# LayerNorm sums taken as the conv leaves PSUM, in place of matmuls over the stored conv output

**Trace summary.** One profiled execution on the slowest core, in us unless ns is written; L12 is line 12 of the kernel. 1 busy time (PEld: TensorE's weight loads), 2 busy tenths in 40 slices (PEclk: granted clock), 3 DMA queues, 4 the chain that ended last, 5 costly groups with the idle time before them and its releaser, 6 DMA issues.

```text
span 2570.9 us, 39452 instructions; the slowest of 8 cores (2560.6 to 2570.9 us)
## 1 busy us (share of the span) xinstructions
PE 2433.5 (95%) x12678; PEld 1121.5 (44%) x12678; DVE 1382.7 (54%) x2099; ACT 1047.4 (41%) x1647; POOL 699.8 (27%) x726
## 2 busy tenths in 40 slices
PE   6999999799999999999989999999999999999998
PEld 3545444344444444444434444444444444444443
DVE  4541111467634666565744444777777777742222
ACT  2213333355543555555542222555555555521111
POOL 4422344322202030303053332233443333310000
PEclk9999999899999999999979999999999999999999
DMA  8743664311212312121265554123232112254652
GB/s 200 197 115 95 144 139 116 96 63 63 66 41 50 50 42 50 42 50 42 57 143 154 161 161 138 42 67 82 68 82 58 50 50 66 74 173 158 195 194 100
DMA packets 180375, 252.82 MB, mean 98 GB/s; under 512 B 57040, under 2 KB 137040, under 8 KB 175952
## 3 DMA queue, kind: packets, MB, share of 16 engines
q1 hardware_dynamic: 161936, 208.35, 26.9%
q0 software_dynamic: 18240, 41.95, 10.2%
HBM read 196.79 MB, written 95.42 MB: 114 GB/s over the span
## 4 chain that ended last, share of the span: by engine, by line
PE 43%; ACT 9%; issue 8%; DVE 7%; POOL 2%; ACTq 0%; DVEq 0%; POOLq 0%
PE ps L37 37%; ACT cv L1476 4%; PE ps L955 3%; DVE cv L1483 3%; DVE ca L1483 2%; ACT ca L1464 2%; POOL ab L1404 2%; PE ps L938 1%; ACT rl L1009 1%; ACT pT L1035 1%; DVE osum L1072 1%; PE ps L127 1%; ACT c0v L1476 0%; PE ps L933 0%; DVE c0a L1483 0%
## 5 line engine op out<-in xcount | busy, mean ns | idle before, releaser
L37 PE MATMUL ps<-t_uT,wuv 128*128 128x512 bf16 x1408 | 332.3, 379 | 20.8 <-DVE cv L1483 9.0
L37 PE MATMUL ps<-t_uT,wua 128*128 128x512 bf16 x1408 | 332.6, 379 | 0.7 <-DVE hT L1292 0.7
L1404 POOL TENSOR_TENSOR ab<-sa,cv 128x512 bf16<-128x512 f32 x154 | 195.8, 1271 | 407.1 <-DVE cv L1483 360.8
L37 PE MATMUL ps<-wd,actt 128*128 128x512 bf16 x1280 | 288.0, 380 | 3.3 <-DVE ca L1483 3.3
L1483 DVE SCALAR_TENSOR_TENSOR cv<-ps,t_vecs,cv 128x512 f32<-128x512 f32 (+1 forms) x352 | 218.3, 662 | 125.3 <-ACT cv L1476 125.3
L37 PEld LDWEIGHTS ps<-t_uT,wuv 128*128 128x128 bf16 x1408 | 129.8, 97 | 210.3 <-issue 71.1
L1483 DVE SCALAR_TENSOR_TENSOR ca<-ps,t_vecs,ca 128x512 f32<-128x512 f32 (+1 forms) x352 | 217.1, 658 | 0.3 <-ACT ca L1464 0.3
L1035 ACT ACTIVATE pT<-ps 128x1024 bf16<-128x1024 f32 (+1 forms) x192 | 179.8, 949 | 91.4 <-PE ps L938 81.8
L1441 ACT ACTIVATE sa<-ca 128x512 f32<-128x512 f32 x154 | 97.1, 630 | 291.7 <-DVE ca L1483 169.5
L37 PEld LDWEIGHTS ps<-t_uT,wua 128*128 128x128 bf16 x1408 | 137.4, 98 | 166.8 <-issue 5.8
L37 PE MATMUL ps<-t_wv,t_uT 128*128 128x512 bf16 x768 | 177.8, 387 | 20.1 <-DVE t_vt L629 12.7
(11 more groups left out here) (152 smaller groups left out, 3556.6 us busy)
## 6 DMA issues: line engine op xcount, KB each, us to landing
act_scr<-ab SPq DMA_DIRECT2D x20, 1024.0 KB, 4.5
t_xt<-x SPq DMA_DIRECT2D x32, 512.0 KB, 5.9
xt<-x SPq DMA_DIRECT2D x32, 512.0 KB, 4.2
h_scr<-hT SPq DMA_DIRECT2D x32, 512.0 KB, 5.3
ht<-h_scr SPq DMA_DIRECT2D x32, 512.0 KB, 3.7
out<-ot SPq DMA_DIRECT2D x32, 512.0 KB, 2.7
v_scr<-t_vt SPq DMA_DIRECT2D x96, 128.0 KB
vb<-v_scr SPq DMA_DIRECT2D x12, 1024.0 KB, 6.9
```

The source lines that it names most:

```text
L37: ins = e.matmul(out, lhsT=l, rhs=m, start=(i == 0), stop=(i == n - 1))
L1404: e.tensor_tensor(out=ab[b][:, tt * 512:(tt + 1) * 512], in0=sa[k % 2][:], in1=buf(n, cv, c0v)[:], op=ALU.mult).then_inc(p_ab, 1)
```

**Starting point.**

| what | value |
| --- | --- |
| time, median of 3 runs | 2570.38 us (2569.02 to 2571.04) |
| the profiled execution's own time | 2572.47 us |
| its span, slowest core | 2570.9 us (cores 2560.6 to 2570.9) |
| TensorE busy | 2433.5 us, 95% |
| VectorE, ScalarE, GpSimd busy | 1382.7, 1047.4, 699.8 us |
| stretch of the GLU, 200 to 425 us | TensorE busy 220.72 of 225 us, VectorE 37.36, ScalarE 71.83, GpSimd 88.12 |
| stretch 460 to 515 us | TensorE busy 41.41 of 55 us, granted clock 0.91 |
| stretch 515 to 769 us | TensorE busy 241.88 of 254 us, VectorE 156.75, ScalarE 126.36, GpSimd 42.22, granted clock 1.00 |

**Computes.**

```python
z = conv_a * jax.nn.sigmoid(conv_gate)              # GLU, 1024 channels
z = depthwise_conv(z, conv_dw_w[l], conv_dw_b[l])   # centred, 31 taps
z = jax.nn.silu(layer_norm(z, conv_ln_g[l], conv_ln_b[l]))
conv_out = z @ w_conv_out[l]
...
merged = gates[:, :, 0] * conv_out + gates[:, :, 1] * attn_out
# layer_norm: mu and the mean of (x - mu)^2 over the 1024 channels, float32
```

**Change tried.** The matmuls with ones and the square of whole y tiles are gone. ScalarE squares each pair of octets after its eviction, and VectorE adds the evicted pair to `acc1` and its square to `acc2`, both float32, over all 64 pairs. At the end VectorE adds the two halves and splits each total into a bfloat16 high and low part; a token tile's sums over partitions are then eight matmuls of 256 columns with a selecting column as weight. The subtraction of the mean moves to GpSimd for tiles 1 to 7. The first two y loads move from SyncE to GpSimd's queue; nine v pieces in place of six go before the last conv group, and `stats(0)` comes one piece earlier. The taps `wt` now arrive in eight parts through three buffers.

```diff
-            onesb = sb(st, "onesb", [128, 128], BF16)
+
+            acc1 = sb(st, "acc1", [128, 2, NM], F32)
+            acc2 = sb(st, "acc2", [128, 2, NM], F32)
+            ysq = [sb(st, "ysq%d" % i, [128, 2, NM], F32) for i in range(2)]
+
+            self_ = sb(st, "self", [128, NPH], F32)
+            sel = sb(st, "sel", [128, NPH], BF16)
...
-            ysq = sb(st, "ysq", [128, 8, 512], BF16)
+
+            tot = [t[:, 0, :] for t in (acc1, acc2)]
+            tot_hi = [t.bitcast(BF16)[:, 0, 0:NM] for t in ysq]
+            tot_lo = [t.bitcast(BF16)[:, 1, 0:NM] for t in ysq]
...
-                for k in range(NVA, NVA + 6):
+                for k in range(NVA, NVA + 9):
                     v_store(k)
                 y_store(7, 0)
                 y_store(7, 1)
-                for h in range(2):
-                    e.wait_ge(d_yo[h], 128)
-                for tt in range(2):
-                    e.dma_start(out=yt[tt][:], in_=y_tile(tt)).then_inc(d_yt[tt], 16)
-                for k in range(NVA + 6, NV):
+                for k in range(NVA + 9, NV):
                     v_store(k)
                 for tt in range(8):
                     if tt + 2 < 8:
 
-                        e.wait_ge(v_sub, 8 * (tt + 1))
+                        if tt == 0:
+                            e.wait_ge(v_sub, 8)
+                        else:
+                            e.wait_ge(p_sub, 8 * tt)
                         e.dma_start(out=yt[tt % 2][:], in_=y_tile(tt + 2)).then_inc(d_yt[tt % 2], 16)
...
+                for h in range(2):
+                    e.wait_ge(d_yo[h], 128)
+                for tt in range(2):
+                    e.dma_start(out=yt[tt][:], in_=y_tile(tt)).then_inc(d_yt0[tt], 16)
+
+                for tt in range(1, 8):
+                    if tt < 2:
+                        e.wait_ge(d_yt0[tt], 16)
+                    else:
+                        e.wait_ge(d_yt[tt % 2], 16 * (tt // 2))
+                    e.wait_ge(v_mean, tt + 1)
+                    for c in range(8):
+                        m = 8 * tt + c
+                        e.wait_ge(a_silu, m - NTN + 1)
+                        e.tensor_tensor(out=tn[m % NTN][:], in0=yt[tt % 2][:, c, :], in1=mean[:],
+                                        op=ALU.subtract).then_inc(p_sub, 1)
...
                 def stats(tt):
-                    b = tt % 2
-                    e.wait_ge(d_yt[b], 16 * (tt // 2 + 1))
-                    if tt >= 1:
+
+                    def over_rows(bk, k):
+                        ins = None
+                        for i in range(2):
+                            p = 2 * tt + i
+                            for t in range(2):
+                                ins = e.matmul(ps[:, bk * 512 + i * NM:bk * 512 + (i + 1) * NM],
+                                               lhsT=cap(sel[:, p:p + 1], [[0, 128]]), rhs=(tot_hi[k], tot_lo[k])[t],
+                                               start=(t == 0), stop=(t == 1), skip_group_check=True)
+                        return ins
+
+                    if tt == 0:
+                        e.wait_ge(v_tot, 6)
+                        e.wait_ge(a_y, 64)
+                    else:
                         e.wait_ge(v_mean, tt)
-                    mm_chain(e, bank(M_), [(onesb[:], yt[b][:, c, :]) for c in range(8)]).then_inc(t_m, 1)
-                    e.wait_ge(p_ysq, tt + 1)
+                    over_rows(M_, 0).then_inc(t_m, 1)
                     if tt >= 1:
                         e.wait_ge(v_var, tt)
-                    mm_chain(e, bank(Q_), [(onesb[:], ysq[:, c, :]) for c in range(8)]).then_inc(t_q, 1)
+                    over_rows(Q_, 1).then_inc(t_q, 1)
...
-                for k in range(NVA, NVA + 6):
+                for k in range(NVA, NVA + 9):
                     v_piece(k)
                 for pair in range(8):
                     conv(7, pair)
-                for k in range(NVA + 6, NVA + 16):
+                for k in range(NVA + 9, NVA + 15):
                     v_piece(k)
                 stats(0)
-                for k in range(NVA + 16, NVA + 22):
+                for k in range(NVA + 15, NVA + 22):
                     v_piece(k)
                 stats(1)
...
+                        e.wait_ge(v_acc, 8 * (c - 1) + 4 * half + 4)
                     for h in range(2):
                         col = Y_[P % 2] * 512 + h * NM
                         ins = e.activation(out=yo[half][:, 2 * (pair % 4) + h, :], in_=ps[:, col:col + NM],
                                            func=AF.Identity, bias=vcol(V_CBQ + 2 * P + h))
                     ins.then_inc(a_y, 1)
+
+                def y_square(c, pair):
+                    P, half = 8 * c + pair, pair // 4
+                    e.wait_ge(a_y, P + 1)
+                    if P >= 2:
+                        e.wait_ge(v_acc, P - 1)
+                    o = 2 * (pair % 4)
+                    e.activation(out=ysq[P % 2][:], in_=yo[half][:, o:o + 2, :], func=AF.Square).then_inc(a_ysq, 1)
...
+                            y_square(c - 1, 2 * (tt - 4))
+                            y_square(c - 1, 2 * (tt - 4) + 1)
+                for k in (NVA + 1, NVA + 4, NVA + 7):
                     v_evict(k)
                 for pair in range(8):
                     conv_evict(7, pair)
-                for k in (NVA + 7, NVA + 10, NVA + 13):
+                    if pair >= 1:
+                        y_square(7, pair - 1)
+                y_square(7, 7)
+                for k in (NVA + 10, NVA + 13):
                     v_evict(k)
                 ln_rstd(0)
...
                 def ln_stat(tt):
                     e.wait_ge(t_m, tt + 1)
+                    if tt == 1:
+                        e.wait_ge(v_sub, 8)
+                    elif tt >= 2:
+                        e.wait_ge(p_sub, 8 * (tt - 1))
                     if tt >= 1:
-                        e.wait_ge(v_sub, 8 * tt)
                         e.wait_ge(a_rstd, tt)
                     e.tensor_copy(out=mean[:], in_=bank(M_)).then_inc(v_mean, 1)
                     e.wait_ge(v_mean, tt + 1)
@@ -640,21 +696,42 @@
                     e.wait_ge(v_msq, tt + 1)
                     e.tensor_tensor(out=var[:], in0=bank(Q_), in1=var[:], op=ALU.subtract).then_inc(v_var, 1)
 
-                def sub(tt, c):
-                    m = 8 * tt + c
+                def sub(c):
+
                     if c == 0:
-                        e.wait_ge(d_yt[tt % 2], 16 * (tt // 2 + 1))
-                        e.wait_ge(v_mean, tt + 1)
-                    if m >= NTN:
-                        e.wait_ge(a_silu, m - NTN + 1)
-                    e.tensor_tensor(out=tn[m % NTN][:], in0=yt[tt % 2][:, c, :], in1=mean[:],
-                                    op=ALU.subtract).then_inc(v_sub, 1)
+                        e.wait_ge(d_yt0[0], 16)
+                        e.wait_ge(v_mean, 1)
+                    e.tensor_tensor(out=tn[c][:], in0=yt[0][:, c, :], in1=mean[:], op=ALU.subtract).then_inc(v_sub, 1)
+
+                def y_sums(P):
+                    c, pair = P // 8, P % 8
+                    o = 2 * (pair % 4)
+                    e.wait_ge(a_y, P + 1)
+                    if P >= 1:
+                        e.wait_ge(v_acc, P)
+                    e.tensor_tensor(out=acc1[:], in0=acc1[:], in1=yo[pair // 4][:, o:o + 2, :], op=ALU.add)
+                    e.wait_ge(a_ysq, P + 1)
+                    e.tensor_tensor(out=acc2[:], in0=acc2[:], in1=ysq[P % 2][:], op=ALU.add).then_inc(v_acc, 1)
+
+                def totals():
+                    e.wait_ge(v_acc, 64)
+                    for k, acc in enumerate((acc1, acc2)):
+                        e.tensor_tensor(out=tot[k], in0=acc[:, 0, :], in1=acc[:, 1, :], op=ALU.add).then_inc(v_tot, 1)
+                    for k in range(2):
+                        e.wait_ge(v_tot, k + 1)
+                        e.tensor_copy(out=tot_hi[k], in_=tot[k]).then_inc(v_tot, 1)
+                    for k in range(2):
+                        e.wait_ge(v_tot, k + 3)
+                        e.tensor_tensor(out=tot_lo[k], in0=tot[k], in1=tot_hi[k], op=ALU.subtract).then_inc(v_tot, 1)
...
-                e.memset(onesb[:], 1.0 / 1024.0).then_inc(v_const, 1)
+                e.tensor_reduce(out=self_[:], in_=cap(ident[:, 0:1], [[1, NPH], [NPH, 8]]), axis=mybir.AxisListType.X,
+                                op=ALU.add).then_inc(v_const, 1)
+                e.wait_ge(v_const, 15)
+                e.tensor_scalar(out=sel[:], in0=self_[:], scalar1=1.0 / 1024.0, scalar2=None, op0=ALU.mult).then_inc(v_const, 1)
+                e.memset(acc1[:], 0.0).then_inc(v_const, 1)
+                e.memset(acc2[:], 0.0).then_inc(v_const, 1)
...
+                    b4 = n - 1
+                    if b4 >= 12 and b4 % 8 >= 4:
+                        y_sums(8 * (b4 // 8 - 1) + 2 * (b4 % 8 - 4))
+                        y_sums(8 * (b4 // 8 - 1) + 2 * (b4 % 8 - 4) + 1)
+                y_sums(54)
+                y_sums(55)
```

(57 more changed lines are left out.)

**Outcome.** Slower: a run takes 0.74% more time than it did.

| | before | after |
| --- | --- | --- |
| time, median | 2570.38 us | 2592.38 us |
| ratio to before, 95% interval | | 1.0074 [1.0056, 1.0093] |
| slowest core of the profiled run | 2570.9 us | 2590.8 us (cores 2570.5 to 2590.8) |

The account below looks back on a forecast made before the run. TensorE was taken to set the pace where the change acts. Gains of 19.3 us in the gates and 5.6 us net in the passage, together 24.9, took 2570.4 to about 2546 us, range 2538 to 2560.

Parts of the forecast that it names:

- the 112 added VectorE operations should fit beside the matmuls: In the GLU, the 112 added VectorE operations were to fit beside the matmuls, with no time charged in the sum.
- the two gains of the forecast: 19.3 us from cheaper statistics matmuls among gates and conv_out tiles, and 5.6 us net between conv and gates.
- The rival that was named: GLU: GpSimd's tap builds hold VectorE's additions, 92 us possible; half delaying z costs 46 us, about 2591 us; slower 0.05.
- The gates: Gates and conv_out tiles: statistics chains of 27.6 us over eight tiles become 64 small matmuls of 8.3 us, gaining 19.3.
- The passage: Conv to gates: of 13.6 us TensorE idle between v pieces, 8 come back through new VectorE work, 5.6 net gain.
- The first tile's subtractions: Between conv and gates: without GpSimd's square, the subtraction that had taken 6.92 us should run freely.

**Why the prediction was wrong.**

The forecast was 2546 us, from 2570.38 before, and the kernel took 2592.38. The main cause is the GLU stretch, from TensorE's first GLU matmul to its last, which grew from 261.3 to 292.0 us on the median core, through two parts of the change that each do it alone. The forecast had left this stretch as it was.

- **The taps.** The change loads the conv's taps in eight pieces and issues each piece on GpSimd's queue ahead of the next GLU weights, whose load already came late (3.4 us of waits in the GLU before). The prediction had no term for this part at all. The kernel before with this part alone took 2592.86 us, its GLU 281.3 us with 17.1 us of waits for weights; so the taps alone cost 20 us of GLU. The waits are only part of it: TensorE's first chain of eight after such a wait was often granted half the clock and took up to 3.57 us in place of 1.89 (on core 2 of that run from 308.67 us, behind a wait of 3.77 us, at a granted clock of 0.50).
- **The additions.** The step "the 112 added VectorE operations should fit beside the matmuls" in the GLU failed. By their amount they fit: with the tap builds cut to 16 columns and the weights loaded ahead of the taps, all additions ran at 0.69 us, the GLU took 257.6 us and the kernel 2537.48. But with both operands in SBUF they wait while GpSimd builds tap weights, on core 0 for 6.59 to 6.78 us in each of five channel groups, and ScalarE's square, the sigmoid and z, the GLU's product that the conv reads, queue up behind them. With the weights put ahead of the taps and everything else as changed, the GLU was still 284.1 us, 15.7 us of it waits for z; with one operand of the additions moved to PSUM for six of eight groups it was 263.5 us, z waited for 0.1 us.
- **Both together.** Taps alone add 20.0 us to the GLU, additions alone (weights ahead) 22.8, both 30.7, neither 0.4: late weights hide part of a late z. With the weights ahead and the additions of seven groups left out, neither delay was there: the kernel took 2546.25 us, the time that was forecast, and the two gains of the forecast came, 17.1 us in the gates and 9.6 in the passage.
- **The rival that was named.** The strongest way to the other side, as the prediction had it, was that GpSimd's builds hold the additions and so z, for about 2591 us. The holding is as described, but the agreement of the time is luck: by itself it costs 22.8 us of GLU and some 7 us of passage (71.1 us with the weights ahead, 63.8 without the additions of seven groups), not the 46 us that had been charged; taps and clock made up the rest. Given 5 in 100, it was underrated, although the trace before had shown such a hold, 6.92 us beside a GpSimd operation; the sum took it only as something that would go away.
- **The gates** (the gates and conv_out tiles). Right, and a little more than forecast: replacing 16 matmuls of 512 columns by eight of 256 was priced at 3.45 - 1.04 us per tile. A group of eight held TensorE 0.87 us, and the stretch with six of the eight tiles' statistics shrank by 16.7 us (255.4 to 238.7), where 6 x 2.41 = 14.5 were forecast.
- **The passage** (from the GLU's last matmul to the first of the gates). 5.6 us net of idle time and the statistics of two tiles, 4.8 us, were forecast, 10.4 us together; 3.5 us came on the median core (73.4 to 69.9 us). The forecast had read its idle time, 13.6 us with one wait of 9.35, on core 6 alone, whose passage was the longest: there 11.0 us came (79.5 to 68.5 us), while core 0, where that wait was 4.69 us, won 0.4. The first tile's subtractions ran at 679 ns. But v evictions now stand behind late z and late additions at the end of the GLU, 5.97 us in one wait on cores 0 and 6; with the additions of seven groups left out the passage took 63.8 us.
- **The clock of two cores.** In the profiled run cores 2 and 3 needed 303.4 and 307.6 us for the GLU, at a granted clock of 0.81 and 0.82 from 303 to 458 us; the other six needed 290.6 to 292.7. The last of those six ended at 2579.8 us and core 3 at 2590.8, so this is about 11 of the 22 us lost, as the measured time goes by the slowest core. In one run of the change no core fell behind, and it took 2577.75 us. Why those cores were slowed was not settled.

**What to carry to other kernels.**

The additions here, with both operands in SBUF and GpSimd's tap builds beside them, could not be priced by their own 0.69 us: one of them took up to 6.78 us, the burst of eight builds beside it 6.31. Where a trace shows such a pair, as the trace before did with 6.92 us beside a GpSimd operation of 7.01, price a wait as long as GpSimd's burst, and look at what stands behind it in order, here ScalarE's square and the sigmoid of the next tile. Putting one operand in PSUM took the wait away here (0.68 to 0.69 us); doing the work where GpSimd is idle might too, but was not tried. And before adding a transfer to a queue, look for a load in that queue that is already waited for: here five loads of taps, each 0.54 us of waiting and 0.59 us of issue ahead of the weights, cost 20 us of GLU, in waits and in clock.

**What the runs showed of the hardware.**

The hold of VectorE was not one GpSimd operation long: one addition stood for 6.63 us while eight builds of about 0.79 us ran back to back. It was not always the whole burst either. With the weights ahead of the taps the first addition beside eight builds took 2.15 us and the second 4.45; and beside builds that came in fours, in the kernel after, additions took 1.13 and 1.31 us and four builds 4.52, in place of 3.18 without additions beside them. What decides which of these comes stays open. The operations with one PSUM operand (multiplications of the same size) took 686 and 681 ns in the mean, and four builds beside them 3.18 us. On core 0 no burst of eight builds ran beside them, so what they would take there was not shown. The addition of 6.63 us was not let in when the first build finished; it ended at 236.29 us, after the last of the eight at 235.74.

In the GLU of the kernel after, waits of 2.9 to 5.5 us were followed by a chain of eight that took 3.13 to 3.57 us in place of 1.89. The two on core 0 that are shown above had a granted clock of 0.57 and 0.55 over the whole chain, and the one of 3.57 us (from 391.40 us) had 0.50. It was not so after every wait of this length: in the kernel before with the taps in pieces, waits of 3.18 us (core 7) and 3.52 us (core 0) were followed by 1.89 us at a granted clock of 1.00.

Cores 2 and 3 were granted 0.81 and 0.82 of the clock over 155 us (303 to 458 us), and chains of eight took 2.27 us there. Cores 0 and 1, on the same die, had 0.94 and 0.96, each with chains of up to 3.57 us in it; so the lowered level stood on two of the die's four cores alone. A pair of neighbouring cores 11 to 25 us behind the median of the others was seen in four of the five runs of the change and in two of three with the weights ahead of the taps. It was seen once in the kernel before, too (2592.43 us), and not in the other five experiments. What brings it on stays open; no run isolates it.
